# Routing of an expert-choice block: affinities per tile, slots by a running sum, gather with the selection stationary

### What does this kernel compute?

```python
def expert_choice_moe(h, w_router, w1, w3, w2):
    B, S, D = h.shape                      # 1, 512, 1024
    aff = jax.nn.softmax(jnp.einsum('bsd,de->bse', h, w_router).astype(jnp.float32), axis=-1)
    cap = CAPACITY_FACTOR * S // N_EXPERTS # 64
    gate, idx = lax.top_k(aff.swapaxes(1, 2), cap)
    xe = jax.vmap(lambda hb, ib: hb[ib])(h, idx)
    def expert(args):
        xt, w1e, w3e, w2e = args
        return (jax.nn.silu(xt @ w1e) * (xt @ w3e)) @ w2e
    ye = lax.map(expert, (xe.swapaxes(0, 1), w1, w3, w2))
    ...                                    # times gate, scatter-add to the tokens

x = x + jnp.einsum('bsc,cd->bsd', mixed, w_out)
x = x + expert_choice_moe(rms_norm_2(x, norm2_g), w_router, w1, w3, w2)
```

### Which lines change?

The affinities are made tile by tile: the unnormalised rows are transposed in halves between the two halves of an output-projection group, the inverse norm goes into the scale of the exponential, and each tile's affinities are transposed by themselves. The index search is gone: the values taken are replaced by -1 in all eight rounds, a mask and a running sum along the tokens give each token its slot, both are transposed back, and SEL compares the running sum with 1 to 64 and multiplies by the mask. The gather keeps SEL on the array and streams the rows, so its result is slots x width; ScalarE copies it, four transposes turn it, and VectorE scales it. Token numbers and gates by slot come from a further small product per expert (`slots`), behind the w2 part.

```diff
@@ scalar
+                act.wait_ge(s["lg_sub"], t + 1)
+                act.activation(AEX[:, t, :], PS[:, 7, t * E:(t + 1) * E], ACT.Exp, scale=rstd[:, t:t + 1], bias=NMX[:, t:t + 1],
+                               accum_out=ESUM[:, t:t + 1]).then_inc(s["lg_exp"], 1)
...
+            def gather_copy(e):
+                act.wait_ge(s["gx_psum"], e + 1)
+                act.activation(XT, PS[:, 7, :], ACT.Copy).then_inc(s["xt_ready"], 1)
@@ vector
-            own(dve.tensor_copy(wk, PS[0:E, 1, :]))
...
-                own(dve.max(v8, wk))
-                own.settle()
-                own(dve.max_index(IDU[0:E, 8 * r:8 * r + 8], v8, wk))
-                if r < CAP // 8 - 1:
-                    own(dve.match_replace(wk, v8, wk, -1.0))
...
+            for r in range(CAP // 8):
+                v8 = VAL[:, 8 * r:8 * r + 8]
+                left = PS[0:E, 6, :] if r == 0 else WK
+                own(dve.max(v8, left))
+                own.settle()
+                own(dve.match_replace(WK, v8, left, -1.0))
+                own.settle()
+            dve.tensor_scalar(MSK, WK, 0.0, None, ALU.is_lt).then_inc(s["msk_ready"], 1)
+            dve.wait_ge(s["msk_ready"], 1)
+            dve.tensor_tensor_scan(CUM, ones[0:E, :].to_broadcast([E, S]), MSK, 0.0, ALU.mult, ALU.add).then_inc(s["cum_ready"], 1)
+            dve.wait_ge(s["tkT_psum"], 1)
+            own(dve.tensor_copy(CMT, PS[:, 2, 0:2 * NT * E]))
             own.settle()
...
             def select(e):
-                col = bass.ds(e * CAP, CAP)
                 for t in range(NT):
-                    i = dve.tensor_scalar(SEL[:, t, :], IDXB[:, col], iota_tok[:, t:t + 1], None, ALU.is_equal)
+                    i = dve.tensor_scalar(SEL[:, t, :], iota_row[:, 1:CAP + 1], CT[:, t, bass.ds(e, 1)], MT[:, t, bass.ds(e, 1)],
+                                          ALU.is_equal, ALU.mult)
                 i.then_inc(s["sel_ready"], 1)
+                dve.tensor_copy(AUXE[:, :, 1:2], AFF[:, :, bass.ds(e, 1)]).then_inc(s["aux_ready"], 1)
...
+            def slots_out(e):
+                dve.wait_ge(s["idg_psum"], e + 1)
+                dve.tensor_copy(IDG, PS[:, 7, 0:2]).then_inc(s["idg_ready"], 1)
@@ tensor
             for t in range(NT):
-                out_project2(2 * t)
+                out_project2(2 * t, 0)
                 if t >= 1:
-                    router_turn(t - 1)
-                out_project2(2 * t + 1)
+                    router_turn(t - 1, 1)
+                out_project2(2 * t, 1)
                 if t >= 1:
-                    logits(t - 1)
-            router_turn(NT - 1)
-            logits(NT - 1)
+                    logits(t - 1, 0)
+                    logits(t - 1, 1)
+                out_project2(2 * t + 1, 0)
+                router_turn(t, 0)
+                out_project2(2 * t + 1, 1)
+                if t >= 1:
+                    turn_aff(t - 1)
+            logits(NT - 1, 0)
+            router_turn(NT - 1, 1)
+            logits(NT - 1, 1)
+            turn_aff(NT - 1)
...
             def gather(e):
                 pe.wait_ge(s["sel_ready"], e + 1)
-                for k in range(KD):
-                    for t in range(NT):
-                        i = pe.matmul(PS[:, 7, k * CAP:(k + 1) * CAP], H2N[:, t, k * P:(k + 1) * P], SEL[:, t, :], start=t == 0, stop=t == NT - 1)
+                for t in range(NT):
+                    for f in range(2):
+                        i = pe.matmul(PS[64 * f:64 * f + 64, 7, :], SEL[:, t, :], H2N[:, t, f * 512:(f + 1) * 512],
+                                      start=t == 0, stop=t == NT - 1, skip_group_check=True)
                 i.then_inc(s["gx_psum"], 1)
+            def slots(e):
+                pe.wait_ge(s["aux_ready"], e + 1)
+                pe.wait_ge(s["xe_ready"], e + 1)
+                for t in range(NT):
+                    for f in range(2):
+                        i = pe.matmul(PS[64 * f:64 * f + 64, 7, 0:2], SEL[:, t, :], AUXE[:, t, :],
+                                      start=t == 0, stop=t == NT - 1, skip_group_check=True)
+                i.then_inc(s["idg_psum"], 1)
+            def gather_turn(e):
+                pe.wait_ge(s["xt_ready"], e + 1)
+                for j in range(4):
+                    i = pe.transpose(PS[:, 7, j * P:(j + 1) * P], XT[:, j * P:(j + 1) * P], ident)
+                i.then_inc(s["xT_psum"], 1)
...
             gather(0)
-            pe.wait_ge(s["idd_ready"], 1)
-            for f in range(2):
-                i = pe.matmul(PS[:, 3 + f, :], ones[0:E, :].to_broadcast([E, P]), IDD[0:E, f * 512:(f + 1) * 512], start=True, stop=True)
-            i.then_inc(s["tkT_psum"], 1)
+            gather_turn(0)
             expert(0, True, False)
```

More of the change, by code:

```diff
@@ L266, in build @@
         XE = cb(KD * CAP).rearrange("p (k c) -> p k c", k=KD)
+        JUNK = A[:, cb_g:cb_g + D]
         YE = cb(512)
+        XT = cb(512)
         H2T = cb(D).rearrange("p (k c) -> p k c", k=KD)
[L269 to L279, removed]
+        WK, MSK = cb(S)[0:E, :], cb(S)[0:E, :]
+        CUM = YE[0:E, :]
+        VAL = cb(CAP)[0:E, :]
+        AFF, AEX = (cb(NT * E).rearrange("p (t e) -> p t e", t=NT) for _ in range(2))
+        CMT = cb(2 * NT * E)
+        MT, CT = (CMT[:, i * NT * E:(i + 1) * NT * E].rearrange("p (t e) -> p t e", t=NT) for i in range(2))
+        AUXE = cb(2 * NT).rearrange("p (t c) -> p t c", t=NT)
+        IDG = cb(2)
+        NMX, ESUM, EINV = cb(NT), cb(NT), cb(NT)
         WSL = [A[:, WS + i * WSLOT:WS + (i + 1) * WSLOT] for i in range(2)]
@@ L673, in _, with expert @@
                 act.wait_ge(s["xo2_done"], 2 * t + 2)
-                if t >= 2:
-                    act.wait_ge(s["h2T_psum"], t - 1)
-                own(act.activation(HR[t % 2], X[:, t, :], ACT.Square, accum_out=stat[:, t:t + 1]))
+                own(act.activation(JUNK, X[:, t, :], ACT.Square, accum_out=stat[:, t:t + 1]))
                 own.settle()
                 rsqrt_seed(rstd[:, t:t + 1], stat[:, t:t + 1], 1.0 / D).then_inc(s["rstat"], 1)
-            act.wait_ge(s["h2_ready"], NT)
+                act.wait_ge(s["lg_sub"], t + 1)
+                act.activation(AEX[:, t, :], PS[:, 7, t * E:(t + 1) * E], ACT.Exp, scale=rstd[:, t:t + 1], bias=NMX[:, t:t + 1],
+                               accum_out=ESUM[:, t:t + 1]).then_inc(s["lg_exp"], 1)
             act.wait_ge(s["op2_psum"], 8)
-            for t in range(NT - 1):
+            for t in range(NT):
                 act.activation(H2N[:, t, :], X[:, t, :], ACT.Copy, scale=rstd[:, t:t + 1]).then_inc(s["h2n_ready"], 1)
-            act.wait_ge(s["lg_sub"], 1)
-            act.activation(AEX, AEX, ACT.Exp).then_inc(s["lg_exp"], 1)
-            act.activation(H2N[:, NT - 1, :], X[:, NT - 1, :], ACT.Copy, scale=rstd[:, NT - 1:NT]).then_inc(s["h2n_ready"], 1)
             act.preload_act_table(ACT.Silu)
-            def expert(e, first):
+            def gather_copy(e):
+                act.wait_ge(s["gx_psum"], e + 1)
+                act.activation(XT, PS[:, 7, :], ACT.Copy).then_inc(s["xt_ready"], 1)
+            def expert(e, first, last_one):
                 act.wait_ge(s["ring_used"], e * CHUNKS + KD)
@@ L694, in expert @@
                 act.activation(S1, PF[:, 0:FH], ACT.Silu).then_inc(s["s1_done"], 1)
+                if not last_one:
+                    gather_copy(e + 1)
                 act.wait_ge(s["ht_psum"], e + 1)
                 act.activation(HT[:, 0:4, :], PF[:, 0:4 * P].rearrange("p (j c) -> p j c", j=4), ACT.Copy).then_inc(s["ht_evA"], 1)
-            expert(0, True)
-            with act.Fori(1, E) as e:
-                expert(e, False)
+            gather_copy(0)
+            expert(0, True, False)
+            with act.Fori(1, E - 1) as e:
+                expert(e, False, False)
+            expert(E - 1, False, True)
         @block.vector
@@ L1097, in residual2, with rowT_out2 @@
                 dve.tensor_tensor(xs, xs, PS[:, i % 4, :], ALU.add).then_inc(s["xo2_done"], 1)
-            def router_row(t):
+            def rowT_out2(t, f):
+                dve.wait_ge(s["h2T_psum"], 2 * t + f + 1)
+                if t >= 1:
+                    dve.wait_ge(s["lg_psum"], t)
+                dve.tensor_tensor(H2T[:, 4 * f:4 * f + 4, :], PS[:, 4 + f, :].rearrange("p (k c) -> p k c", k=4),
+                                  bc(prm_c("n2g", 4 * f, 4), P), ALU.mult).then_inc(s["h2T_ready"], 1)
@@ L1114, in _, with logit_max, affinities @@
-            for t in range(NT):
+            def logit_max(t):
+                dve.wait_ge(s["lg_psum"], t + 1)
+                own(dve.tensor_reduce(NMX[:, t:t + 1], PS[:, 7, t * E:(t + 1) * E], AX.X, ALU.max, negate=True))
+                own.settle()
+                dve.tensor_tensor(NMX[:, t:t + 1], NMX[:, t:t + 1], rstd[:, t:t + 1], ALU.mult).then_inc(s["lg_sub"], 1)
+            def affinities(t):
+                dve.wait_ge(s["lg_exp"], t + 1)
+                own(dve.reciprocal(EINV[:, t:t + 1], ESUM[:, t:t + 1]))
```

(118 more changed lines are left out.)

30 lines of the change are left out of this document (5 added, 25 removed).

### Where does the old version spend its time?

How to read it: one execution, slowest core, us unless ns; L and a number is a source line. 1 busy time by engine, 2 the same in 40 slices (tenths; PEclk the granted TensorE clock), 3 DMA queues, 4 the chain that set the end, 5 groups by cost and what they waited for, 6 DMA issues and landing times.

```text
span 2082.0 us, 21098 instructions
## 1 busy us (share of the span) xinstructions
PE 1865.3 (90%) x8704; PEld 867.0 (42%) x8704; DVE 479.8 (23%) x945; ACT 195.8 (9%) x390; POOL 15.0 (1%) x30
## 2 busy tenths in 40 slices
PE   7998999999987959999988989989889889889897
PEld 4545445444444435443442433433433424334332
DVE  2453345224338240101101101101101011011011
ACT  2130014101135110000000000000000000000000
POOL 0000000100000000000000000000000000000000
PEclk9899799999997977999999999999999999999999
DMA  6102020134110615999999999999999999999998
GB/s 237 45 0 81 0 81 1 41 109 119 61 41 1 278 56 218 425 425 425 425 425 425 426 426 426 425 425 426 425 426 426 426 424 425 426 425 426 426 425 348
DMA packets 82037, 598.54 MB, mean 287 GB/s; under 512 B 8825, under 2 KB 18169, under 8 KB 32713
## 3 DMA queue, kind: packets, MB, share of 16 engines
q1 hardware_dynamic: 81992, 597.93, 69.6%
HBM read 591.38 MB, written 2.10 MB: 285 GB/s over the span
## 4 chain that ended last, share of the span: by engine, by line
PE 66%; DMA 25%; DVE 5%; ACT 2%; issue 1%; SPq 0%; DVEq 0%; ACTq 0%
DMA arena<-in_w 25%; PE PS L1208 21%; PE PS L1676 14%; PE PS L1645 11%; PE PS L1633 6%; PE PS L1688 3%; PE PS L1508 1%; PE PS L1665 1%; PE PS L1331 1%; PE PS L1391 1%; DVE arena L785 1%; PE PS L1261 1%; PE PS L1421 1%; PE PS L1405 1%; DVE arena L1180 1%
## 5 line engine op out<-in xcount | busy, mean ns | idle before, releaser
L1645 PE MATMUL PS<-arena 128*64 128x512 f32 (+1 forms) x3072 | 636.3, 563 | 90.2 <-DMA arena<-in_w 90.2
L1208 PE MATMUL PS<-arena 128*128 128x512 f32 (+6 forms) x1168 | 447.9, 543 | 3.9 <-DVE arena L996 1.4
L1645 PEld LDWEIGHTS PS<-arena 128*64 128x64 f32 x3072 | 210.8, 137 | 517.8 <-issue 365.5
L1676 PE MATMUL PS<-arena 128*64 128x512 f32 x1408 | 308.6, 596 | 20.3 <-ACT arena L696 19.7
L1208 PEld LDWEIGHTS PS<-arena 128*128 128x128 f32 (+1 forms) x1168 | 210.3, 194 | 226.0 <-issue 216.1
L1676 PEld LDWEIGHTS PS<-arena 128*64 128x64 f32 x1408 | 120.5, 138 | 197.3 <-issue 172.0
L1169 DVE TENSOR_TENSOR arena<-arena,PS 128x1408 f32<-128x1408 f32 x16 | 25.9, 1622 | 706.0 <-PE PS L1645 706.0
L1633 PEld LDWEIGHTS PS<-arena 128*128 128x128 f32 x1024 | 122.1, 201 | 10.3 <-issue 10.3
L1633 PE MATMUL PS<-arena 128*128 128x64 f32 x1024 | 124.3, 285 | 1.2 <-DVE arena L1158 1.2
L694 ACT ACTIVATE arena<-PS 128x1408 f32<-128x1408 f32 x16 | 21.5, 1344 | 731.2 <-PE PS L1645 731.2
L1688 PE MATMUL PS<-arena 64*128 64x512 f32 x256 | 77.1, 629 | 12.6 <-DVE arena L1180 12.6
(11 more groups left out here) (242 smaller groups left out, 906.3 us busy)
## 6 DMA issues: line engine op xcount, KB each, us to landing
arena<-in_w SPq DMA_DIRECT2D x384, 1408.0 KB, 34.2
arena<-in_w_in SPq DMA_DIRECT2D x5, 2048.0 KB, 8.2
arena<-in_w_in SPq DMA_DIRECT2D x8, 1024.0 KB, 6.6
arena<-in_w_out SPq DMA_DIRECT2D x4, 2048.0 KB, 8.4
arena<-arena SPq DMA_DIRECT2D x64, 67.5 KB, 2.2
arena<-in_tab SPq DMA_DIRECT2D x1, 2304.0 KB
arena<-in_w_in SPq DMA_DIRECT2D x1, 2176.0 KB, 18.6
arena<-in_x SPq DMA_DIRECT2D x4, 512.0 KB, 6.5
```

Source lines behind the costliest of these rows:

```text
L1208: i = pe.matmul(dst, lhs(k), rhs(k), start=k == 0, stop=k == KD - 1)
L1645: i = pe.matmul(PS[64 * f:64 * f + 64, bank + c // 512, 0:w], XE[:, k, :], slot[:, f * FH + c:f * FH + c + w], start=k == 0, stop=k == KD ...
L1676: ins = pe.matmul(PS[64 * d:64 * d + 64, 6, :], HT[:, j, 64 * f:64 * f + 64], W2R[:, f, j, d * 512:(d + 1) * 512], start=f == 0 and j == 0 ...
```

### What were the times without the change?

| what | before |
|---|---|
| time, median of 3 runs | 2083.11 us (2082.53 to 2084.12) |
| profiled execution: its time, its span | 2083.84 us, 2082.0 us |
| TensorE busy / VectorE / ScalarE, share of the span | 90% / 23% / 9% |
| DMA: moved, rate from 832 us on | 598.54 MB, 424 to 426 GB/s in all but the last slice |
| last matmul of the output projection ends | 749.4 us |
| gather matmuls of experts 0 and 1 (L1633) | 13.89 us and 7.29 us |
| eight transposes of a tile (L1599) at full and at half clock | 1.04 us and 1.97 us |
| one expert in the steady part | 81.36 us |

### Faster or slower?

Faster: a run takes 1.0% less time than it did.

The changed kernel takes 2061.2 us (median of 4 runs, 2060.78 to 2061.41) against 2082.82 us before (4 runs of the same session, 2082.47 to 2084.12). The ratio is 0.9897, 95% interval 0.9886 to 0.9909: 21.6 us less.

What follows compares the result with a forecast made beforehand. From 804.55 us the weights' DMA at 423 GB/s was taken as the bound. The first expert would start some 17.5 us earlier, less 2 to 5 us for half clock, leaving 14 us: 2069 us, range 2064 to 2074.

Steps and rivals of the forecast that it cites:

- the path: Ahead of the first expert: removals and additions up to its first freed ring slot start it some 17.5 us earlier.
- the step on the clock: First expert: with the shorter gather more of it falls into half clock, refills wait for slots; 2 to 5 us off.
- That nothing in the steady part would show: Later experts: changes to gather, transposes or slots cannot show, as TensorE waits about 34.5 us per expert for weights.
- That the time follows the first refill: First expert's first freed ring slot: the weight stream restarts then, and everything behind moves with it.
- The routing: Ahead of the first gather: about 6 us less before the first maximum, 5 us less searching, 1.5 us added.
- 6 us ahead of the first maximum: Behind the last projection: half a tile instead of a whole, no normalised copy, no joint softmax; about 6 us saved.
- The second term: Top-k rounds: index searches removed, about 5 us; mask, running sum, transposes, wider copy added, about 1.5; net 3.5 us.
- The index product that went: Behind the first gather: the product that spread the indices is removed, saving 3.71 us.
- copy and transposes that came: Behind the first gather: the copy, four transposes and their gaps add about 2.5 us.
- The shorter gather: First gather: half of its 13.89 us at half clock is removed, about 7 us.
- The way to slower: First expert: gaps around the gather keep half clock for all 16 chunks, 79 us, giving 2090 us; slower 0.02.

### Why was the prediction wrong: the path was right, the step on the clock failed?

**Main cause.** The kernel became 21.6 us faster because the stream of expert weights restarts about 22 us earlier (782.47 instead of 804.55 us). The stream runs at 423 to 426 GB/s from there to the end, and from the first refill of the ring to the end of the span it takes 1277.45 us before and 1277.13 after. The gain is made between the last output-projection matmul and that refill, a stretch that shrank from 55.12 to 31.04 us. Two kernels in between divide it. With the new routing and the old gather the stretch was 40.30 us, so the routing is worth 14.8 us (softmax per tile, half a tile instead of a whole one behind the last projection, no index searches, no product that spreads the indices). The new gather took it from there to 31.04 us, another 9.3 us. Of the routing's part only the index searches were tested by themselves; the rest is read from the profiles. Against both, the last projection matmul ends 2.0 us later in the profiles, which the change explains in part, as the router products of the third tile (1.85 us) and half of the transposes of the fourth (0.60 us) now stand ahead of it; executions differ there by as much.

**That nothing in the steady part would show: right.** With the new gather for the first expert alone and the old one for the fifteen others the kernel took 2061.71 us, the same. The reason given, that TensorE waits about 34.5 us per expert for weights, misread the chain of waits: that is time which the chain spends in the DMA. In one period of the steady part TensorE waited 6.8 us for weights before and 8.8 us after the change, so a gather of 3.4 instead of 7.3 us, less the transposes and the slot products that came with it, only lengthened the wait. As an estimate from these waits, the room there is about 7 us per expert and not 34; no run added more work than that.

**That the time follows the first refill: right.** In eight kernels with stretches of 31.0 to 55.1 us ahead of it, what follows the first refill took 1276.8 to 1277.5 us.

**The routing: right in its parts, a little short.** The prediction had 6 us ahead of the first maximum and a net 3.5 us for rounds, mask and running sum. Measured from the last projection matmul, 9.1 us went ahead of the first maximum, 7.1 us after the 2 us by which that matmul was later. The second term was 3.3 us. The index product that went (3.6 us) and the copy and transposes that came (2.1 us of the 2.5 put down) were as forecast. With the eight index searches put back alone the time rose to 2066.81 us, 5.6 us more, about what they take (5.4 us as expected, 5.3 us in the profile).

**The step that failed: the clock.** The prediction said that, with a shorter gather, more of the first expert would fall into half clock, and took off 2 to 5 us. It was the opposite. The old gather ran at half clock for its whole 13.89 us, and the clock returned at 803.6 us, in the first expert. In the new gather it returned 3.4 us after the start, so the gather took 5.34 us instead of the roughly 7 that were put down, and the first expert ran at full clock from the start: its first chunk was used after 2.62 us instead of 4.25. Where 3.5 us were taken off, 1.6 were gained; that is 5.1 of the 7.8 us by which 2069 us missed. The shorter gather is 1.5 more, and what went ahead of the first maximum (7.1 instead of 6) is 1.1.

**What the runs showed of that.** Was it the form of the gather, or the earlier and shorter pause ahead of it? With the old gather put back into the changed kernel, behind the same short pause, it took 13.89 us at half clock, and the time was 2070.63 us. With the new gather alone in the old kernel, behind the old long pause, the clock was back 4 us after its start, and the time was 2072.2 us. So it is what TensorE runs after the pause. And with the old gather left alone in the old kernel, but TensorE kept busy up to it so that it began at full clock, it took 7.33 us and the kernel 2073.55 us. The stretch to the first refill was 44.90 us, 10.2 less than before, against 44.87 us with the new gather alone.

So a full clock and the new form bring the same when each comes alone, which does not make the clock all that the new form gains. The parts of the latter can only be estimated. Had the clock stayed at half behind the new gather in the old kernel, the gather would have taken about 6.9 us (twice the 3.43 us that it takes at full clock in later experts) instead of 5.6, the product that spreads the indices 3.8 instead of 2.0, the four transposes 0.3 more and the first chunk 4.25 instead of 2.62. That is about 5 us, half of the 10.25; the other half is the form itself, 16 records of 512 columns instead of 64 of 64 columns, each with a weight load. In the changed kernel, which has no such product, the same working gives the returned clock about 3.5 us of the gather's 9.3. With the clock full all along the form would be worth less: the way from the gather's start to the first expert's is 9.17 us with the old gather at full clock, and 8.90 us with the new one with its first 4 us at half clock, which is about 6.7 us without them. No run held the clock at half under the new gather.

The Trainium skill (TensorE: Matmul & The Clock Gate, "Part 1: The HAM clock gate") says that the clock is set by how busy the array was of late. The trace agrees for the pauses: half clock after the top-k, full clock when it was filled. But during the 13.89 us of the old gather at half clock the windows put TensorE's busy time at all of the time, so the busy time of the profile alone does not tell when the clock returns. Why the two forms differ in this was not settled: they differ in the columns that a matmul streams (64 or 512), in what stands on the array, and in how weight loads alternate with matmuls (13.73 us of loads in 13.89 us before), and no run changed one of these by itself. Two stretches of the kernel before, far ahead of the change, bear on it without settling it; they stand in the last section.

**The way to slower** (half clock for all of the first expert, 2090 us) did not happen: in none of the eight kernels did half clock last longer than about 4.3 us into the first expert.

### What carries over to other kernels?

Where a stream of weights bounds all that follows, look for the event that restarts it, and count only what moves that event; the same code fifteen times in the steady part was worth nothing here, once ahead of the restart it was worth 10 us. Behind a pause of TensorE, do not take the clock's return from the kernel before: it depends on what is run next, so price a rewritten stretch with the clock at either level and give the range both. A long piece of DMA in the chain of waits is not idle time of an engine: read the room from the engine's own waits. When testing what a clock costs by filling a pause, close also the last microsecond ahead of the measured work, and read the granted clock in windows before believing the time.

### What did the runs show of the hardware that was not expected?

- Sixty-four matmul records of 64 columns in a row, each with its weight load, 13.89 us with no gap, left the granted clock at 0.50 in three kernels (before, before with 18 added matmuls, and the changed one with the old gather); the same instructions, begun at 1.00, held 1.00 and took 7.33 us. Whether they would hold it for longer is not shown.
- Matmuls of 512 columns, with 128 rows x 64 columns of weights on the array, brought the clock back 2.8 to 4.5 us after their start: in the new gather (3.4, 4 and 4.5 us) and, behind an old gather at half clock, in the first expert (3.3, 4.3 and about 2.8 us).
- A busy TensorE both lost the clock and failed to bring it back in the kernel before, far ahead of the change. From about 43 us it ran matmuls of 16 and 32 columns, each with a weight load (most of 128x128) and without a gap; the clock fell from 1.00 to 0.50 at 49.2 us and stayed there (first two rows). From 204.3 to 218.8 us it ran matmuls of up to 512 columns with only 64 rows of weights (64x16 and 64x128), with weight loads in 5.34 of 14.5 us, and the clock stayed at 0.50 (third row; TensorE is busy there by the records, whose ends are modelled). Matmuls of 512 columns with weights of 128x64 followed, and it was back 4.5 us after their start.

```profile
46.00:49.00 3.00, 3.00 (x29) 3.00 (x28) 0.00 (x1) 0.00 (x0) 0.00 (x0) 1.00 0.75 212
50.00:56.40 6.40, 6.40 (x43) 6.34 (x42) 0.00 (x0) 0.00 (x0) 0.00 (x0) 0.50 0.44 164
204.30:218.80 14.50, 14.50 (x22) 5.34 (x22) 6.21 (x13) 0.00 (x0) 0.00 (x0) 0.50 0.08 26
```

- Pauses of 1.10 and 1.19 us with four small matmul records between them, at 775.0 to 777.8 us, were followed by the fall of the clock. The old gather behind them did not bring it back for the next 20 us, and with it went nearly the whole effect of 16.9 us of added matmuls (2081.78 us, ratio 0.9995).
- A MAX8 over 16 partitions x 512 elements in PSUM took 0.69 us, as in SBUF (0.68), and a running sum over 512 elements 1.21 us.
